# Norms between the late tiles of a mixer's in-projection, and latent projections around the output norm

### Which function is being tuned?

```python
def even_mixer(u, pos, s0, conv0, past_ckv, past_kr, w_in, conv_w, a_log, dt_bias, norm_w,
               q_norm, w_q_b, kv_norm, w_kv_b, w_out):
    proj = u @ w_in                                             # 1024 -> 2504 columns
    qkv, conv_new = causal_conv(conv0, proj[..., :GDN_QKV], conv_w)
    qkv = jax.nn.silu(qkv)
    q = l2_norm(qkv[..., :nq].reshape(B, L, GDN_H, GDN_DK)) * (GDN_DK ** -0.5)
    k = l2_norm(qkv[..., nq:2 * nq].reshape(B, L, GDN_H, GDN_DK))
    v = qkv[..., 2 * nq:].reshape(B, L, GDN_H, GDN_DV)
    z = proj[..., OFF_Z:OFF_B].reshape(B, L, GDN_H, GDN_DV)
    beta = jax.nn.sigmoid(proj[..., OFF_B:OFF_A])
    g = -jnp.exp(a_log) * jax.nn.softplus(proj[..., OFF_A:OFF_QA] + dt_bias)
    o, s_new = gated_delta(q, k, v, beta, g, s0)                # chunks of 64 tokens
    o_gdn = (rms_norm(o, norm_w) * jax.nn.silu(z)).reshape(B, L, GDN_H * GDN_DV)
    cq = rms_norm(proj[..., OFF_QA:OFF_KVA], q_norm)            # query latent, 256 wide
    qh = (cq @ w_q_b).reshape(B, L, MLA_H, MLA_NOPE + MLA_ROPE)
    ckv = rms_norm(proj[..., OFF_KVA:OFF_KVA + MLA_KV_LORA], kv_norm)   # key and value latent, 128 wide
    kv = (keys_ckv @ w_kv_b).reshape(B, keys_ckv.shape[1], MLA_H, MLA_NOPE + MLA_V)
    ...                                                         # rotary parts, attention
    out = jnp.concatenate([o_gdn, o_mla], axis=-1) @ w_out
```

### Which lines change?

The in-projection's column blocks are put in another order: after the twelve tiles of q, k and v come the key and value latent with the gates, then the query latent, then z, which was ahead of the latents. From block 4 on TensorE takes the tiles one by one on two pairs of banks, each with semaphores of its own, and the sums and broadcasts of the norms stand between them on the two other pairs. The squares, roots and gate functions on ScalarE and the reciprocals and multiplications on VectorE are spread over the same tiles, in two groups (q and k, and the latents). ScalarE copies a tile out ahead of the silu that was before it. Behind the chunk scan the query projections of the latent attention begin ahead of the output norm's sums, the norm's broadcasts follow the last of them, and each key product waits for its own head's multiplication. Three groups of warm-up matmuls go (22, 20 and 20), a fourth of six goes as well, and the last level of the last block gets five more and two more.

```diff
+    LATE = 4
+    LATE_TILES = 2 * (10 - LATE)
+    MIX_TILES = [kvraw[:, :], misc[:, :], qa[:, 0, :], qa[:, 1, :]] + [zg[:, h, :] for h in range(HEADS)]
+
...
+    def mix_in_tensor(pe):
+        head(pe, "mix_in", 1)
+        for b in range(2, LATE):
+            product(pe, "mix_in", b, 2, KD, u_hi, u_lo)
+        hi, lo = tile_of(u_hi), tile_of(u_lo)
+        for ti in range(LATE_TILES):
+            b, m_ = LATE + ti // 2, ti % 2
+            wh, wl = weights(g_in + b, 2, KD)
+            if m_ == 0:
+                pe.wait_ge(s_wlo, g_in + b + 1)
+            if ti < 2:
+                pe.wait_ge(s_evac, g_in + LATE - 1)
+            else:
+                pe.wait_ge(s_lt, ti - 1)
+            for k in range(KD):
+                mm = three(pe, late_pair(ti), wh[:, k, m_, :], wl[:, k, m_, :], halves(hi(k)), halves(lo(k)),
+                           k == 0, k == KD - 1)
+            mm.then_inc(s_blk if m_ else s_ld, 1)
+            if 2 <= ti <= 5:
+                pe.wait_ge(s_evac, g_in + LATE)
+                for n_ in range(2 * ti - 4, 2 * ti - 2):
+                    norm_sum(pe, n_)
+            if ti == 9:
+                pe.wait_ge(s_ru, 5)
+                for n_ in range(8, 11):
+                    norm_sum(pe, n_)
+            for j in {6: (0, 1), 7: (2, 3), 8: (4, 5), 9: (6,), 10: (7, 8), 11: (9,)}.get(ti, ()):
+                norm_spread(pe, j)
+        norms_tensor(pe)
...
+        for b in range(LATE):
             split_hi(act, g_in + b + 2)
             act.wait_ge(s_blk, g_in + b + 1)
             if b == 0:
                 wait_u(act, 1)
...
+                last = evacuate(pair(2 * (b % 2) + m_), 2 * b + m_)
             last.then_inc(s_evac, 1)
...
+            if b:
+                conv_silu(2 * b - 1)
+            conv_silu(2 * b)
+        for ti in range(LATE_TILES):
+            b = LATE + ti // 2
+            if ti % 2 == 0:
+                split_hi(act, g_in + b + 2)
+            wait_late_tile(act, ti)
+            if ti < 4:
+                evacuate(late_pair(ti), 2 * LATE + ti).then_inc(s_lt, 1)
+            else:
+                act.activation(halves(MIX_TILES[ti - 4]), late_pair(ti), ACT.Copy).then_inc(s_lt, 1)
+            if ti % 2:
+                act.wait_ge(s_lt, ti + 1)
+                act.nop().then_inc(s_evac, 1)
+            if ti == 0:
+                conv_silu(2 * LATE - 1)
+            if 1 <= ti <= 4:
+                for n_ in range(2 * ti - 2, 2 * ti):
+                    norm_square(act, n_)
+                conv_silu(2 * LATE + ti - 1)
+            if ti == 5:
+                norm_std(act, 0)
+            if ti == 6:
+                gates_first(act)
+            if ti == 7:
+                gates_softplus(act)
+            if ti == 8:
+                for n_ in range(8, 11):
+                    norm_square(act, n_)
+            if ti == 9:
+                norm_std(act, 1)
+            if ti == 10:
+                gates_second(act)
 
     def mix_in_vector(dve):
...
+        for b in range(LATE):
             split_lo(dve, g_in + b + 2)
             dve.wait_ge(s_evac, g_in + b + 1)
             for m_ in range(2):
...
+                conv(2 * b + m_)
+        for b in range(LATE, 6):
+            split_lo(dve, g_in + b + 2)
+            for m_ in range(2):
+                ti = 2 * (b - LATE) + m_
+                dve.wait_ge(s_lt, ti + 1)
+                conv(2 * b + m_)
+        split_lo(dve, g_in + 8)
+        norm_start(dve)
+        norm_inverse(dve, 0)
+        split_lo(dve, g_in + 9)
+        for j in range(4):
+            norm_apply(dve, j)
+        split_lo(dve, g_in + 10)
+        for j in range(4, 6):
+            norm_apply(dve, j)
+        gates_decay(dve)
+        norm_apply(dve, 6)
+        norm_inverse(dve, 1)
+        split_lo(dve, g_in + 11)
+        gates_last(dve)
+        for j in range(7, 10):
+            norm_apply(dve, j)
+        norms_vector(dve)
...
+    def norm_buffer(n_):
+
+        return sqn[:, n_ % 2, :] if n_ < 8 or n_ == 10 else sqm[:, n_ - 8, :]
...
+    def norm_square(act, n_):
+        if n_ < 8:
+            act.wait_ge(s_qkv, n_ + 1)
+        else:
+            act.wait_ge(s_lt, 8)
+            act.wait_ge(s_qkv, QT)
+        if 2 <= n_ < 8:
+            act.wait_ge(s_nss, n_ - 1)
+        if n_ == 10:
+            act.wait_ge(s_nss, 8)
+        act.activation(norm_buffer(n_), norm_source(n_), ACT.Square).then_inc(s_nsq, 1)
+
+    def norm_sum(pe, n_):
+
+        pe.wait_ge(s_nsq, n_ + 1)
+        j = n_ if n_ < 8 else (0, 0, 1)[n_ - 8]
+        for a in range(2):
+            m = pe.matmul(pair(2)[0:16, a, :], onecol[:, 15 - j:31 - j], halves(norm_buffer(n_))[:, a, :],
+                          start=n_ in (0, 8), stop=n_ in (7, 10))
+        m.then_inc(s_nss, 1)
+
+    def norm_std(act, part):
+        if part == 0:
+            act.wait_ge(s_nss, 8)
+            act.activation(halves(rn[0:8, :]), pair(2)[0:8], ACT.Sqrt, bias=cols[0:8, C_RNB:C_RNB + 1],
+                           scale=cols[0:8, C_RNS:C_RNS + 1]).then_inc(s_nst, 1)
+        else:
+            act.wait_ge(s_nss, 11)
+            act.activation(halves(rn[32:34, :]), pair(2)[0:2], ACT.Sqrt, bias=cols[0:2, C_LNB:C_LNB + 1],
+                           scale=cols[0:2, C_LNS:C_LNS + 1]).then_inc(s_nst, 1)
+
+    def norm_inverse(dve, part):
+        dve.wait_ge(s_nst, part + 1)
+        r = rn[0:8, :] if part == 0 else rn[32:34, :]
+        dve.reciprocal(r, r).then_inc(s_rn, 1)
+
+    SPREAD_PAIR = (2, 3, 2, 3, 2, 3, 3, 2, 3, 2)
+    SPREAD_FREE = (0, 0, 1, 2, 3, 4, 6, 5, 7, 8)
...
+    def norm_spread(pe, j):
+
+        pe.wait_ge(s_rn, 1 if j < 8 else 2)
+        if j >= 2:
+            pe.wait_ge(s_ru, SPREAD_FREE[j])
+        if j == 7:
+            pe.wait_ge(s_nst, 2)
+        r, c = (slice(0, 8), j) if j < 8 else (slice(32, 34), 24 + j)
+        for a in range(2):
+            m = pe.matmul(pair(SPREAD_PAIR[j])[:, a, :], ident[r, c:c + 1].broadcast_to([r.stop - r.start, P]),
+                          halves(rn[r, :])[:, a, :], start=True, stop=True)
+        m.then_inc(s_rb, 1)
+
+    def norm_apply(dve, j):
...
+
+    def gates_first(act):
         step = lambda ins, n_: (ins.then_inc(s_ga, 1), act.wait_ge(s_ga, n_))
-
...
     def norms_tensor(pe):
-        pe.wait_ge(s_evac, g_in + 10)
-        for n_ in range(11):
...
-        pe.wait_ge(s_wlo, g_mla + 1)
-        keep_warm(pe, 7, 22)
-        pe.wait_ge(s_rn, 1)
-        for j in range(10):
...
         pe.wait_ge(s_gv, 6)
         pe.wait_ge(s_ru, 10)
+        pe.wait_ge(s_lt, LATE_TILES)
...
                 c = scan_beside(j, lv)
                 for b, t0, n_ in blocks:
                     first_product(b, n_, lv)
+                if len(blocks) == 1 and lv == LEVELS - 1:
+                    keep_warm(pe, 1, 5)
...
                 if len(blocks) == 1:
-                    keep_warm(pe, 1, 3)
+                    keep_warm(pe, 1, 3 if lv < LEVELS - 1 else 5)
...
         chunk_output(pe, 8)
-        keep_warm(pe, 1, 6)
 
     def scan_vector(dve):
...
         chunk_update(dve, 8)
+        for m_ in range(2):
+            dve.wait_ge(s_ch, m_ + 1)
+            dve.tensor_tensor(cq_lo[:, m_, :], qa[:, m_, :], cq_hi[:, m_, :].bitcast(F32),
+                              ALU.subtract).then_inc(s_cl, 1)
         dve.wait_ge(s_s0, 16)
         chunk_next_state(dve, 8)
+        dve.wait_ge(s_ch, 3)
+        dve.tensor_tensor(ck_lo[:, :], ckv[:, :], ck_hi[:, :].bitcast(F32), ALU.subtract).then_inc(s_cl, 1)
         dve.wait_ge(s_st, 10)
...
     def scan_scalar(act):
         act.activation(zg[:, :, :], zg[:, :, :], ACT.Silu).then_inc(s_zs, 1)
+        act.wait_ge(s_su, 9)
+        act.wait_ge(s_ru, 10)
+        act.wait_ge(s_mk, 16)
+        for m_ in range(2):
+            act.activation(cq_hi[:, m_, :], qa[:, m_, :], ACT.Copy).then_inc(s_ch, 1)
+        act.activation(ck_hi[:, :], ckv[:, :], ACT.Copy).then_inc(s_ch, 1)
         chunk_copy(act, 8)
 
+
+    QUERY_PAIR = (0, 3, 1, 0, 3, 1)
+    GATED_PAIR = (2, 0, 3, 1)
+    VALUE_BANK = (4, 5, 0, 1, 6, 7, 2)
...
     def onorm_scalar(act):
         act.wait_ge(s_oc, 9)
         for h in range(HEADS):
-            if h >= 2:
-                act.wait_ge(s_nss, 11 + h - 1)
-            act.activation(sqm[:, h % 2, :], og[:, h, :], ACT.Square).then_inc(s_nsq, 1)
+            act.activation(sqo[:, h, :], og[:, h, :], ACT.Square).then_inc(s_nsq, 1)
...
+    def onorm_std(act):
         act.wait_ge(s_nss, 15)
-        act.activation(halves(rows[0:4, :]), pair(0)[0:4], ACT.Sqrt, bias=cols[0:4, C_OEPS:C_OEPS + 1],
+        act.activation(halves(ostd[0:4, :]), pair(2)[0:4], ACT.Sqrt, bias=cols[0:4, C_OEPS:C_OEPS + 1],
                        scale=1.0 / P).then_inc(s_nst, 1)
...
+    def onorm_high(act):
         for h in range(HEADS):
...
-    def onorm_tensor(pe):
+    def onorm_sums(pe):
         pe.wait_ge(s_oc, 9)
...
-        keep_warm(pe, 7, 20)
-        pe.wait_ge(s_rn, 2)
+
+    def onorm_spread(pe):
+        pe.wait_ge(s_rn, 3)
```

(160 more changed lines are left out.)

67 lines of the change are left out of this document (19 added, 48 removed).

### What did one profiled run look like?

The page is one execution under the profiler, slowest core; times in us unless marked ns, Lnnn a source line. Parts: engine busy times, 40 slices in busy tenths (PEclk is TensorE's granted clock), DMA queues, the critical chain, the costliest instruction groups (busy, mean ns, idle before and its releaser), DMA issues.

```text
span 2597.9 us, 41272 instructions
## 1 busy us (share of the span) xinstructions
PE 2484.4 (96%) x18165; PEld 2378.1 (92%) x18165; DVE 1451.8 (56%) x2310; ACT 720.3 (28%) x1000; POOL 142.1 (5%) x215
## 2 busy tenths in 40 slices
PE   6999999999899989999999999999989999999996
PEld 6999999997788759999999999999978989999996
DVE  4767765671653433865465496677767445333333
ACT  3211121534232432421111331222155333211113
POOL 2000000200000000200000110000000011000001
PEclk9999999999898899999999999999989999999998
DMA  6445542222000103344244244343425222222221
GB/s 278 149 163 184 186 163 87 72 88 49 1 1 1 43 4 120 129 163 139 91 165 145 80 146 169 110 149 128 149 66 143 67 82 82 78 73 94 82 68 51
DMA packets 55874, 275.11 MB, mean 106 GB/s; under 512 B 7216, under 2 KB 17008, under 8 KB 33040
## 3 DMA queue, kind: packets, MB, share of 16 engines
q1 hardware_dynamic: 38304, 177.43, 20.0%
q0 software_dynamic: 15952, 91.73, 10.2%
q10 hardware_dynamic: 1440, 3.32, 0.4%
HBM read 259.13 MB, written 13.32 MB: 105 GB/s over the span
## 4 chain that ended last, share of the span: by engine, by line
PE 66%; DVE 4%; ACT 1%; DMA 1%; issue 1%; SPq 0%; POOL 0%; DVEq 0%; ACTq 0%
PE ps L271 49%; PE ps L278 4%; PE ps L495 2%; PE ps L478 1%; PE ps L289 1%; PE ps L1069 1%; DVE x L597 1%; PE ps L1078 1%; PE ps L1082 0%; PE ps L1478 0%; PE ps L1296 0%; PE ps L1287 0%; PE ps L1281 0%; PE ps L1477 0%; DVE ln_rstd_tail L593 0%
## 5 line engine op out<-in xcount | busy, mean ns | idle before, releaser
L271 PE MATMUL ps<-u_hi,w_hi 128*128 128x288 f32 x3040 | 651.0, 296 | 2.6 <-DVE w_lo L263 1.6
L271 PE MATMUL ps<-u_hi,w_lo 128*128 128x288 f32 x3040 | 649.6, 295 | 0.0
L271 PE MATMUL ps<-u_lo,w_hi 128*128 128x288 f32 x3040 | 649.5, 295 | 0.0
L263 DVE TENSOR_TENSOR w_lo<-w_raw,w_hi 128x2048 fp32r<-128x2048 f32 (+3 forms) x184 | 360.6, 1960 | 393.3 <-ACT w_hi L255 389.1
L255 ACT ACTIVATE w_hi<-w_raw 128x2048 fp32r<-128x2048 f32 (+3 forms) x184 | 303.4, 1649 | 896.2 <-DMA w_raw<-in_w_in 419.4
L271 PEld LDWEIGHTS ps<-u_hi,w_hi 128*128 128x128 f32 x3040 | 489.8, 189 | 3.4 <-DVE w_lo L263 1.9
L271 PEld LDWEIGHTS ps<-u_hi,w_lo 128*128 128x128 f32 x3040 | 489.5, 189 | 0.0
L271 PEld LDWEIGHTS ps<-u_lo,w_hi 128*128 128x128 f32 x3040 | 489.4, 189 | 0.0
L619 DVE SCALAR_TENSOR_TENSOR ada_out<-ada_w,c_act 128x1024 f32<-128x1024 f32 x272 | 317.0, 1220 | 27.8 <-DMA ada_w<-in_w_ada 25.8
L271 PE MATMUL ps<-h_lo,w_hi 128*128 128x288 f32 x1392 | 293.3, 295 | 0.0
L271 PE MATMUL ps<-h_hi,w_hi 128*128 128x288 f32 x1296 | 280.9, 298 | 0.0
(11 more groups left out here) (380 smaller groups left out, 2631.7 us busy)
## 6 DMA issues: line engine op xcount, KB each, us to landing
w_raw<-in_w_in SPq DMA_DIRECT2D x88, 1024.0 KB, 4.8
ada_w<-in_w_ada POOLq DMA_DIRECT2D x64, 1024.0 KB, 5.0
w_raw<-in_w_out SPq DMA_DIRECT2D x32, 768.0 KB, 4.3
w_raw<-in_w_out SPq DMA_DIRECT2D x32, 640.0 KB, 3.9
w_raw<-in_w_mix_in SPq DMA_DIRECT2D x10, 1024.0 KB, 4.8
ada_w<-in_w_ada SPq DMA_DIRECT2D x8, 1024.0 KB, 26.3
output_matrices<-wm_new POOLq DMA_DIRECT2D x8, 576.0 KB, 3.1
wm<-output_matrices POOLq DMA_DIRECT2D x8, 576.0 KB, 4.4
```

The costliest lines, as they stand in the source:

```text
L263: dve.tensor_tensor(w_lo[:, g % NS, 0:WIDTH[g]], w_raw[:, g % NS, 0:WIDTH[g]], w_hi[:, g % NS, 0:WIDTH[g]].bitcast(F32), ALU.subtract).the ...
L271: m = pe.matmul(out[:, a, :], w, mv[:, a, :], start=start and n_ == 0, stop=stop and n_ == 2)
```

### How long did it take before?

| what | us |
|---|---|
| median of 3 runs | 2601.75 |
| lowest, highest | 2580.27, 2606.94 |
| the profiled execution's own time | 2599.6 |
| its span in the profile | 2597.9 |
| TensorE busy in it | 2484.4 (96%) |
| VectorE busy | 1451.8 (56%) |
| ScalarE busy | 720.3 (28%) |
| DMA, mean rate over the span | 106 GB/s |

### What was expected?

TensorE was taken to set the end almost throughout. Savings of 22 us (in-projection's end), 1 us (warm start) and 15.5 us (around the output norm) sum to 38.5 off 2601.75, so 2563 us, range 2552 to 2580.

### What happened to the run time?

Faster: a run takes 1.1% less time than it did.

The changed kernel takes 2566.8 us (median of 4, 2550.14 to 2573.66) beside 2595.76 us for the kernel before (median of 4): ratio 0.9888, 95% interval 0.9842 to 0.9933, that is 17 to 41 us less. Four further runs beside twenty of the kernel before gave 0.9842 (0.9785 to 0.9900).

The account below looks back on a forecast made before the run.

Parts of the forecast that it names:

- Behind the last tile remain about 5 us of 47.5: In-projection's end: one broadcast, its multiplication, five transposes and two copies remain, about 5 us of the 47.5 us stretch.
- The norm matmuls cost 20 us among the tiles, at 0.97 us a norm: Late in-projection: 11 sums and 10 broadcasts, at 0.97 us a norm at full clock, add about 20 us.
- the prediction's own terms: In-projection to gated-delta part: 47.5 us less 20 for norm matmuls and 5 behind the last tile, given as 22 saved.
- Few new waits: Late in-projection: ScalarE and VectorE under half busy, each result due a tile or more later; few new waits, no size.
- The clock stays near 1 among the products: In-projection: broadcasts, before in a stretch with granted clock 0.63, should stay near 1 among products.
- The gated-delta part begins warm, 1 us more: Start of the gated-delta part, behind the in-projection: the stage begins warm, saving 1 us more.
- In the latent stage the 24.5 us ahead of the query products shrink to 9, so 15.5 off: Last chunk output to first latent product: queries fill 24.5 us of waits; 8 us norm matmuls, 1 us waiting remain.
- Later stages only start earlier: Everything behind the two changed stretches: stages only start earlier, with no further saving or cost counted.
- The strongest way to a slower kernel, half clock through small norm matmuls: Among the tiles, or from missing warm-ups: half clock for some 85 us gives back all 40, 2606 us; slower 0.03.

Follow-up runs that it names:

- A run in which only the last came: The changed kernel without the seven warm-up matmuls added in the last level of the last gated-delta block; 2545.64 us in its one run, beside 2584.23 before.

### Why was the prediction right, and where its sum was off?

The main cause of the gain is that work which TensorE had to wait for now runs beside products that it has to do anyway. In the in-projection the stretch behind the last tile, 47.3 us of waits, norm matmuls and warm-ups, shrank to 3.8 us, while the norm matmuls made the in-projection 24.7 us longer; with this half of the change alone the kernel took 2567.86 us against 2593.32 (ratio 0.9914). Query products around the output norm shortened the latent stage, from the end of the last chunk output to the first score product, from 54.9 to 43.3 us; with that half alone the kernel took 2579.0 us (0.9928). Both together gave a ratio of 0.9842 in the series in which the halves were run and 0.9888 in the first comparison. The warm-up matmuls that the change drops were not the gain: the kernel before without them and with nothing else changed took 2599.2 us against 2593.32 (ratio 1.0035).

Point by point:

- *Behind the last tile remain about 5 us of 47.5.* Right: 3.8 us in all five profiles with the new in-projection. The stretch before was 47.3 us from the end of the last product, 47.7 from its start.
- *The norm matmuls cost 20 us among the tiles, at 0.97 us a norm.* Too low. 0.97 us is what four recorded matmuls take in a row of their own. Between products two norms cost 2.12 us by the distance of the product rows around them, 1.06 a norm. Only 20 of the 21 stand among the tiles, as the last broadcast follows the last tile; in the run without a stretch of lower clock they made the in-projection 22.1 us longer, with 0.6 us of waiting for the reciprocal in it. The stretches of lower clock added 1.2 to 4.6 us in all. With two of them the in-projection grew by 24.7 us. Saved: 18.7 us instead of 22 (the prediction's own terms give 22.5) by this pair of profiles, 20.1 with the half alone.
- *Few new waits.* Right: the reciprocal ahead of the first broadcasts was the one new wait of TensorE among the tiles, 0.3 to 0.7 us.
- *The clock stays near 1 among the products.* Missed. In each of the four profiles in which the broadcasts contract over 8 rows there were one to three stretches at half clock, of 3.4 us, once 6.8, all begun 1.8 to 3.3 us behind the start of a pair of broadcasts, none behind the sums. With the broadcasts contracting over 64 rows there was none, and the in-projection took 124.8 us, 22.1 more than before the change.
- *The gated-delta part begins warm, 1 us more.* Not seen: 174.0 us after, 172.9 before. This stage took between 163.9 and 174.0 us in eight profiles, at granted clocks from 0.98 to 0.91, with and without the change ahead of it.
- *In the latent stage the 24.5 us ahead of the query products shrink to 9, so 15.5 off.* Right in mechanism, too high by 4 us: 11.6 us by the pair of profiles. The new stretch was priced at full clock, but the first queries ran at half clock from the scan's end (5.45 us for 24 matmuls, 3.46 where the clock was up), the output norm's broadcasts partly (5.78 us, 4.07 where it was up), and the key products too: 6.58 us beside 5.13 at full clock with the old order. A run in which only the last came took 40.3 us in this stage, 14.6 less than before the change.
- *Later stages only start earlier.* The attention, with its work unchanged, took 72.3 us instead of 69.8 at a clock of 0.89 instead of 0.95. It took 69.1 to 73.2 in the eight profiles, in step with the clock, so this is no cost of the change that is shown.
- *The strongest way to a slower kernel, half clock through small norm matmuls.* The direction was real and the size wrong: 1.2 to 4.6 us among the tiles by the profiles, and in the first of them 3.2 us in the output norm's broadcasts and the key products, instead of 40.

The forecast of 38.5 us off stands beside 29 us (17 to 41) of the first comparison and about 41 us (26 to 56) of the second. The stages that the change acts on saved less: 18.7 + 11.6 = 30.3 us in the first profile of the changed kernel and 18.7 + 13.0 = 31.7 in its second. That the second comparison comes nearer to 38.5 is luck, from stages that the change doesn't touch. Between two single profiles the gated-delta and attention stages can differ by 10 us, in step with the clock, so the 28 us of the first pair are read as 30.3 us saved and 1.4 us of an earlier start, less the 3.6 us by which those two stages were longer.

### What carries over to other kernels?

A serial chain of small steps behind a long product stage gives back its waits when its inputs can be made early (here 47.3 us shrank to 3.8, and 24.7 came back as small matmuls among the products): order the columns so that what the chain needs comes first, give the small matmuls banks of their own, and let each result be due a tile later. Price the moved work at what it costs between products, and both the old and the new stretch at the same clock. Warm-up matmuls in a wait showed no cost here (without 68 of them the kernel was 0.35% slower); drop them where real work takes their place. Read a gain of about 1% by the stages that the change acts on, as unchanged stages can differ by as much between two executions.

### What did the runs show of the hardware?

A busy TensorE can fall to the lower clock. In windows in which it was busy without a gap, the granted clock was 0.50 to 0.58 (1.2 GHz with a part at 2.4 GHz) for 3.4 us, once for 6.8, behind broadcasts that contract over 8 or 4 rows; among the tiles, behind sums over 128 rows and in one profile behind broadcasts over 64 rows, it stayed at 1.00. By the Trainium skill, "TensorE: Matmul & The Clock Gate", section "What's actually happening", the gate follows how busy the array has been; the traces add that here being busy alone did not hold it up. That the few rows are the cause is not shown: it rests on one changed run, in which three pairs of broadcasts over 64 rows were followed by no fall and the 4-row broadcasts of the output norm by one, while 5 of 12 pairs over 8 rows had none either.

Two small matmuls that read different rows can run beside each other. The broadcasts over rows 0 to 7 and over rows 32 and 33, issued one behind the other, took 1.25 us for eight recorded matmuls, and two over the same eight rows 2.20.

The clock wandered under one code: the same gated-delta instructions took 174.0 us in one run and 165.5 in another, with mean clocks of 0.92 and 0.97.

The same products ran at two paces. From the out-projection of layer 0 to the end the eight profiles differ by up to 28.6 us with the same code (1607.0 to 1635.7 us), and the in-projection's third block began at 514.0 to 515.0 us in five of them and at 522.1 to 523.5 in three. Waits of TensorE and the granted clock differ too little for that. What differs is the distance between products of 288 columns, which is 130.0 ns throughout some feed-forward parts and 133.3 ns throughout others, at a granted clock of 1.00 in both. Two windows of the changed kernel's second profile, in its first feed-forward part and in its third: us, busy time of TensorE, its weight loads, VectorE, ScalarE and GpSimd (with the number of instructions), granted clock, DMA share, GB/s.

```profile
300.00:340.00 40.00, 40.00 (x310) 40.00 (x309) 28.34 (x40) 8.02 (x7) 1.70 (x4) 1.00 0.45 158
1700.00:1740.00 40.00, 40.00 (x303) 40.00 (x302) 30.11 (x39) 7.88 (x7) 2.14 (x4) 1.00 0.40 146
```

A part at the shorter distance takes about 9 us less. One of the four parts had it in the profile of the kernel before and in the first of the changed kernel, three had it in the second. What sets it stays open.
